# Weight sums of a seven-product down projection: accumulating transfers from POOL's queue in place of VectorE additions, with the products in another order

**Profile.** One profiled execution on the slowest core, in us unless ns is written; L12 is line 12 of the kernel. 1 busy time (PEld: TensorE's weight loads), 2 busy tenths in 40 slices (PEclk: granted clock), 3 DMA queues, 4 the chain that ended last, 5 costly groups with the idle time before them and its releaser, 6 DMA issues.

```text
span 1286.9 us, 23663 instructions
## 1 busy us (share of the span) xinstructions
PE 1231.6 (96%) x9878; PEld 1189.2 (92%) x9878; DVE 884.5 (69%) x1519; ACT 465.3 (36%) x578; POOL 241.3 (19%) x325
## 2 busy tenths in 40 slices
PE   5999998899999999999989899999999999999897
PEld 5979995578999999999989899999999999999897
DVE  5468897776365688566678864556666966656985
ACT  5242336652243234233233453334323432222432
POOL 1101002135223222122220220033222302122100
PEclk9999999999999999999989999999999999999997
DMA  6573312023043213323212332122322132321131
GB/s 222 166 126 134 130 34 81 1 88 114 1 154 99 84 49 135 110 85 99 83 66 73 104 132 99 66 98 67 115 92 89 66 132 83 99 83 66 66 105 67
DMA packets 36432, 121.05 MB, mean 94 GB/s; under 512 B 8968, under 2 KB 10312, under 8 KB 31976
## 3 DMA queue, kind: packets, MB, share of 16 engines
q1 hardware_dynamic: 31576, 107.68, 25.7%
q0 software_dynamic: 2048, 10.54, 2.4%
q10 hardware_dynamic: 2704, 1.35, 0.4%
HBM read 115.94 MB, written 3.61 MB: 93 GB/s over the span
## 4 chain that ended last, share of the span: by engine, by line
PE 79%; DVE 12%; issue 5%; ACT 2%; POOL 1%; DMA 0%; DVEq 0%; SPq 0%; ACTq 0%; POOLq 0%
PE ps L1546 12%; PE ps L1547 12%; PE ps L1549 12%; PE ps L1226 4%; PE ps L1571 4%; PE ps L1572 4%; PE ps L1573 4%; PE ps L1229 4%; PE ps L1227 3%; PE ps L1093 2%; PE ps L1094 2%; PE ps L1096 2%; DVE ul L2153 2%; PE ps L1498 2%; PE ps L1175 2%
## 5 line engine op out<-in xcount | busy, mean ns | idle before, releaser
L1546 PE MATMUL ps<-xh,uh 128*128 128x260 f32 x1408 | 368.5, 283 | 0.0
L1547 PE MATMUL ps<-xl,uh 128*128 128x260 f32 x1408 | 367.8, 283 | 0.0
L1549 PE MATMUL ps<-xh,ul 128*128 128x260 f32 x1408 | 282.7, 282 | 0.0
L1546 PEld LDWEIGHTS ps<-xh,uh 128*128 128x128 f32 x1408 | 265.6, 189 | 0.1
L1547 PEld LDWEIGHTS ps<-xl,uh 128*128 128x128 f32 x1408 | 265.0, 188 | 0.1
L893 ACT ACTIVATE uh<-rawb 128x1024 fp32r<-128x1024 f32 (+1 forms) x148 | 151.5, 1029 | 245.2 <-PE ps L1549 148.6
L1549 PEld LDWEIGHTS ps<-xh,ul 128*128 128x128 f32 x1408 | 216.8, 188 | 0.0
L2153 DVE TENSOR_TENSOR ul<-rawb,uh 128x1024 fp32r<-128x1024 f32 (+1 forms) x148 | 176.2, 1194 | 58.5 <-ACT uh L893 58.2
L1571 PE MATMUL ps<-h_ring,uh 128*128 128x260 f32 x560 | 161.5, 288 | 15.0 <-DVE res L2240 15.0
L1572 PE MATMUL ps<-h_ring,uh 128*128 128x260 f32 x560 | 160.5, 287 | 0.0
L1573 PE MATMUL ps<-h_ring,ul 128*128 128x260 f32 x560 | 160.3, 286 | 0.0
(11 more groups left out here) (360 smaller groups left out, 2242.9 us busy)
## 6 DMA issues: line engine op xcount, KB each, us to landing
rawb<-in_wblocks SPq DMA_DIRECT2D x120, 512.0 KB, 3.5
w_raw<-in_wstream SPq DMA_DIRECT2D x26, 1024.0 KB, 5.1
rawb<-in_wblocks SPq DMA_DIRECT2D x16, 384.0 KB, 3.6
res<-in_x_t SPq DMA_DIRECT2D x4, 520.0 KB, 7.8
out_y<-yt SPq DMA_DIRECT2D x8, 260.0 KB, 2.2
tab<-bias_by_distance SPq DMA_DIRECT2D x16, 128.0 KB
wor<-in_wstream SPq DMA_DIRECT2D x4, 512.0 KB, 5.8
wm<-in_sgu_w ACTq DMA_DIRECT2D x1, 512.0 KB, 3.4
```

The costliest lines, as they stand in the source:

```text
L1546: pe.matmul(out[h], wh, xh[:, k, cols], start=(k == 0), stop=False)
L1547: pe.matmul(out[h], wh, xl[:, k, cols], start=False, stop=False)
L1549: ins = pe.matmul(out[h], wl, xh[:, k, h * HT:(h + 1) * HT], start=False, stop=(k == 7))
```

**Timings so far.**

| | us |
|---|---|
| time, median of three runs | 1288.14 (1287.69 to 1289.79) |
| the profiled execution | 1288.63, its span 1286.9 |
| TensorE busy | 1231.6 (96%) |
| VectorE busy | 884.5 (69%) |
| ScalarE busy | 465.3 (36%) |
| POOL busy | 241.3 (19%) |
| mean granted TensorE clock | 0.985 of full speed |

**Reference program.**

```
def conv_ffn(hn, buf, w_up, cw, cb, w_down):
    g, u = split_cols(hn @ w_up, (D_FF, D_FF))          # D_MODEL 1024, D_FF 2816
    gc, new_buf = causal_dwconv(g, buf, cw, cb)
    return (jax.nn.gelu(gc) * u) @ w_down, new_buf
...
yp = yp + conv_ffn(rmsnorm(yp, norm_ffn[layer]), ...)[0]
```

**Patch.** The four sums of a down step are no longer formed by VectorE. POOL issues four transfers that add into their destination: block b2 from device memory onto b0 in place (T1, after P1's parts are made), b3 onto b2 in place (T3), then T3 onto a copy of b0 that an additional load has put into `t2s` (T2), and, after P6's parts are made, b1 onto `t2s` (T4). ScalarE's waits for a sum are now waits for such a transfer. The order of the products becomes P1, P2, Q5, P6, Q3, P7, Q4, and the loads of the blocks, with their waits, follow it.

```diff
-PRODUCTS = ("P1", "P2", "P6", "Q5", "P7", "Q3", "Q4")
+PRODUCTS = ("P1", "P2", "Q5", "P6", "Q3", "P7", "Q4")
...
+            def load_extra(d):
+                e, w = DOWN.index(d), 2 * width(d)
+                if e:
+                    sp.wait_ge(u_lo, U_LO + unit_of(DOWN[e - 1], "Q4") + 1)
+                sp.dma_start(t2s[:, 0:w], wblocks[block_index(d, 0), :, 0:w]).then_inc(ext_in, 16)
...
+                elif DS[d - 1][0] == "up":
+                    load_block(d, 0)
+                    load_block(d, 1)
+                    load_extra(d)
+                    load_block(d, 2)
+                    load_block(d, 3)
+                else:
+                    for b in (0, 3, 2, 1):
+                        load_block(d, b)
+                    load_extra(d)
...
-                if name in ("P6", "Q5"):
-                    act.wait_ge(t_dve, T_DVE + 2 * e + (1 if name == "Q5" else 2))
-                elif name in ("P7", "Q4"):
-                    act.wait_ge(t_late, T_LATE + 2 * e + (1 if name == "P7" else 2))
+                if name == "Q5":
+                    act.wait_ge(t1_in, T1_IN + 16 * e + 16)
+                elif name == "P7":
+                    act.wait_ge(t3_in, T3_IN + 16 * e + 16)
+                elif name in ("P6", "Q4"):
+                    act.wait_ge(t24_in, T24_IN + 32 * e + (16 if name == "P6" else 32))
...
-            def weight_sums(d):
-                e, w = DOWN.index(d), 2 * width(d)
-                dve.wait_ge(blk_in[2], BLK_IN[2] + 16 * LOADS[d, 2])
-                tt(rawb[0][:, 0:w], rawb[0][:, 0:w], rawb[2][:, 0:w], ALU.add).then_inc(t_dve, 1)
-                dve.wait_ge(blk_in[3], BLK_IN[3] + 16 * LOADS[d, 3])
-                dve.wait_ge(t_dve, T_DVE + 2 * e + 1)
-                tt(t2s[:, 0:w], rawb[0][:, 0:w], rawb[3][:, 0:w], ALU.add).then_inc(t_dve, 1)
...
-                if name == "P1":
-                    weight_sums(d)
-                elif name in ("P2", "P6") and DS[d][0] == "down":
-                    later_sum(d, name)
...
+            def first_sums(d):
+                e, w = DOWN.index(d), 2 * width(d)
+                add = lambda out, src: pool.dma_start(out[:, 0:w], src, accum_op=ALU.add)
+                pool.wait_ge(u_lo, U_LO + unit_of(d, "P1") + 1)
+                add(rawb[0], wblocks[block_index(d, 2), :, 0:w]).then_inc(t1_in, 16)
+                pool.wait_ge(blk_in[2], BLK_IN[2] + 16 * LOADS[d, 2])
+                pool.wait_ge(blk_in[3], BLK_IN[3] + 16 * LOADS[d, 3])
+                add(rawb[2], rawb[3][:, 0:w]).then_inc(t3_in, 16)
+                pool.wait_ge(t3_in, T3_IN + 16 * e + 16)
+                pool.wait_ge(ext_in, EXT_IN + 16 * e + 16)
+                add(t2s, rawb[2][:, 0:w]).then_inc(t24_in, 16)
+
+            def last_sum(d):
+                w = 2 * width(d)
+                pool.wait_ge(u_lo, U_LO + unit_of(d, "P6") + 1)
+                pool.wait_ge(blk_in[1], BLK_IN[1] + 16 * LOADS[d, 1])
+                pool.dma_start(t2s[:, 0:w], rawb[1][:, 0:w], accum_op=ALU.add).then_inc(t24_in, 16)
...
             def ffn_step(d):
...
                     states_out(d - 1)
+                if kind == "down":
+                    last_sum(d)
                 if g is not None and g % 2:
                     form_sums(layer, g)
+                if d + 1 in DOWN and DS[d + 1][1] == layer:
+                    first_sums(d + 1)
```

More of the change, by code:

```diff
@@ L146, with block_index @@
 LOADS = loads()
+def block_index(d, b):
+    return sum(len(blocks_of(e)) for e in range(d)) + blocks_of(d).index(b)
 DOWN = [d for d in range(NDS) if DS[d][0] == "down"]
@@ L471, in build_step @@
         ev_dve, EV_DVE = sc_free, 8
-        t_dve, T_DVE = cmp_done, 32
-        t_late, T_LATE = lg_done, 32
+        t1_in, T1_IN = kv_in[0], 64
+        t3_in, T3_IN = kv_in[1], 64
+        t24_in, T24_IN = kv_in[2], 64
+        ext_in, EXT_IN = p_done, 32
         hf_sum, HF_SUM = ix_done, 4
@@ L623, in _ @@
             load(13, 1)
-            def load_blocks(d):
[L627 to L645, removed]
@@ new lines, in block_free, with load_block @@
+            def block_free(d, b):
+                e = max(e for e in range(d) if b in blocks_of(e))
+                if DS[e][0] == "up":
+                    sp.wait_ge(u_lo, U_LO + FIRST[e] + b % 2 + 1)
+                elif b == 1:
+                    sp.wait_ge(t24_in, T24_IN + 32 * DOWN.index(e) + 32)
+                else:
+                    sp.wait_ge(u_lo, U_LO + unit_of(e, {0: "Q5", 2: "P7", 3: "Q3"}[b]) + 1)
+            def load_block(d, b):
+                kind, layer, f, _ = DS[d]
+                if kind == "up" and f < 2:
+                    sp.wait_ge(w_hi, (13, 25)[layer] + f)
+                    sp.wait_ge(w_lo, (13, 25)[layer] + f)
+                else:
+                    block_free(d, b)
+                w = 2 * width(d)
+                sp.dma_start(rawb[b][:, 0:w], wblocks[block_index(d, b), :, 0:w]).then_inc(blk_in[b], 16)
@@ new lines, in load_extra @@
+            def load_extra(d):
[3 more added lines that the diff above has]
+                sp.dma_start(t2s[:, 0:w], wblocks[block_index(d, 0), :, 0:w]).then_inc(ext_in, 16)
+            def load_blocks(d):
+                if DS[d][0] == "up":
+                    for b in blocks_of(d):
+                        load_block(d, b)
[5 more added lines that the diff above has]
+                    load_block(d, 3)
+                else:
+                    for b in (0, 3, 2, 1):
+                        load_block(d, b)
+                    load_extra(d)
@@ L667, in _ @@
             sp.wait_ge(u_lo, U_LO + unit_of(FFN_END[0], "Q5") + 1)
-            sp.wait_ge(t_late, T_LATE + 12)
+            sp.wait_ge(t24_in, T24_IN + 32 * 6)
             load(S0["in_c"], 0)
-            sp.wait_ge(u_lo, U_LO + unit_of(FFN_END[0], "Q3") + 1)
+            sp.wait_ge(u_lo, U_LO + unit_of(FFN_END[0], "P7") + 1)
             load(S0["in_c"] + 1, 1)
@@ L951, in down_squares @@
                 d = FFN_END[layer] - 1 + g // 2
-                act.wait_ge(ev_dve, EV_DVE + EV[d, "Q4" if g % 2 else "Q3"])
+                act.wait_ge(ev_dve, EV_DVE + EV[d, "Q4" if g % 2 else "P7"])
                 first = 4 * (g // 2) + 1 - g % 2
@@ L975, in ffn @@
                             if layer == 0 and j == 4:
-                                act.wait_ge(unit_mm, UNIT_MM + unit_of(d, "P7") + 1)
+                                act.wait_ge(unit_mm, UNIT_MM + unit_of(d, "Q3") + 1)
                                 split(S0["in_c"], 0)
@@ L2296, in ffn @@
                                 split(S0["in_c"], 0)
-                                dve.wait_ge(ev_dve, EV_DVE + EV[d, "Q3"])
+                                dve.wait_ge(ev_dve, EV_DVE + EV[d, "P7"])
                                 fill_in_c(4)
```

**After the run.** The edit cost 4.4% of the run time.

The changed kernel takes 1346.51 us (1341.85 to 1347.36) beside 1288.29 for the one before (medians of four runs each): ratio 1.0443 (95% interval 1.0417 to 1.0468), 58 us slower, and outside the range of the prediction.

What follows compares the result with a forecast made beforehand. The prediction took TensorE to bound the kernel; VectorE's relief -18, Q4's wait +13 and the transfers +11 summed to +6 us: 1294 us, range 1279 to 1318 (faster 0.31, within 0.2% 0.12, slower 0.57).

Steps and rivals of the forecast that it cites:

- The term that failed: Accumulating transfers in down steps: about 6 us per sum with issue, two in a row for T2, together about +11 us.
- three-pair steps: Down steps with three pairs: some 10 us between P1's parts and P6, so a wait of some 3 us.
- The slack: Time between P1's parts and P6 in a down step: some 14 us for four pairs, 10 for three.
- VectorE's relief, -18 us: Down steps: four additions per step leave VectorE; most of TensorE's 15 us of stops and the low clock vanish, about -18 us.
- Q4 behind P7, +13 us: Twelve down steps: Q4 accumulates in P7's banks and waits until VectorE has read P7, 1.1 us per step, +13 us.
- upper case: Transfers of 9 us each: all eight down steps that follow another stall 4 us or more, clock falls, 1320 us.
- The clock: Entering the second channel chunk: granted clock 0.81, then 0.84, about 3 us more per layer, expected to vanish with the stops.

**Why the prediction was wrong.**

**Main cause.** The accumulating transfers that replace VectorE's sums land too late, above all that for T2, which P6 needs. Without them, with order and loads as changed, the kernel takes 1287.9 us, ratio to the one before 1.0004 (0.9994 to 1.0013); with them 1346.5. They cost the whole 58.6 us. They are late because three of them (T1, T3, T2) stand end to end in POOL's queue between P1's weight parts and T2, 14.9 us in the second down step of layer 0, and because each moves its data at half the pace of a plain one (0.33 us against 0.16 for a 4096-byte packet). Either remedy takes most of it away: with T3 issued ahead of T1 1311.2 us, with plain transfers in place of accumulating ones 1302.2.

**The term that failed.** The prediction put the transfers at about 6 us each, two in a row ahead of T2, some waiting in the three-pair steps, +11 us in all; they cost 58.6. A single transfer was sized about right: 5.3 to 5.5 us to landing for 512 KB. The count was wrong. T3 does not depend on T1, but it was issued behind it in the same queue, and its packets began only as T1's ended, so it landed after 7.4 us and T2's second addition could be issued only then. From the issue of T1 to the last packet of T2 it was 14.58 us in that step; with T3 issued ahead of T1 it was 10.21, about the two transfers that were counted on. The slack was forecast as some 14 us for four pairs and some 10 for three. An estimate from the traces bears the first out: without the transfers 16.6 us pass in that step between P1's parts and P6's start, of which 3.35 are needed behind T2's last packet, so 13.3 are left. Three transfers exceed that, and in the three-pair steps, where they took 10.9 to 11.7 us, also the 10 forecast there. The prediction also stopped at P6: in the changed kernel the stops ahead of P6 are 20.2 us, but another 22.4 stand ahead of Q3 and P7 (4.3 of them in layer 0's last step, where a stop stands without the transfers too). VectorE works in order, and additions of finished products wait behind low parts whose data is missing: P6's addition, for which P7 waits, stands behind Q4's low parts and so behind T4, which is issued only after P6's parts. With each addition put ahead of the low parts, P7's stops fell from 13.0 to 0.1 us, while TensorE then waited for the weight parts themselves; the kernel took 1334.8 us.

**VectorE's relief, -18 us.** Mechanism right, size nearly, as far as it can be counted: no run leaves the sums out in the old order. With the transfers left out in the new order, so that VectorE forms no sums and nobody waits for them, 11 of the 16.8 us of stops (the new ones ahead of Q4 not counted) and 3.8 of the 7.1 us of slower products went, about -15. What stayed, 5.85 us, is a stop in layer 0's last step, where VectorE waits for POOL to finish parts of the next stage's input before it can add products; that is no matter of sums. In the changed kernel itself the relief cannot be seen: VectorE waits where it used to work.

**Q4 behind P7, +13 us.** Right: without the transfers TensorE stops 15.7 us for it, 1.04 us in eight steps (1.1 forecast) and about 1.85 in the four where VectorE makes low parts of activations and weights between P7's end and its addition. What the prediction did not see is that this order lives on the relief: with VectorE still forming the sums, the new order takes 1326.4 us, 39 more than the old one. So the parts do not add as the prediction took them to; taken one after the other they are: order +39, sums off VectorE -38.5, transfers +58.6.

**The rivals.** The forecast's upper case, 9 us per transfer and 1320 us, had a longer transfer and stops in eight steps; there were shorter transfers, one more in the chain and stops in all twelve. In the four steps behind an up step, where the prediction assumed enough time, POOL came to the transfers only after copies that wait for VectorE; starting them ahead of the copies was worth another 8.5 us (1311.2 to 1302.7). More traffic as such is not the main cause: the kernel of 1302.7 us moves the same bytes as the changed one.

**The clock.** Of the 58 us, 14 are products that ran slower around the stops: a granted clock of 0.80 in the mean over the last step of layer 0, where TensorE was busy 17.7 of 26 us. The stretches granted the lower of the two levels, 1.2 GHz or half of full speed, add up to 44.4 us between the first and the last down product, 13.7 before and 6.8 with the transfers left out. Half of that, 22, 7 and 3 us, is about what the products took longer in these kernels (21.0, 7.1 and 3.3). The prediction had seen such stretches in the kernel before and counted only on their end.

**What to carry to other kernels.**

When work moves from an engine to a queue, count the transfers that stand in that queue between the first input and the need, independent ones too, at their landing times; an order of issue by need alone was worth 35 us here. An engine that works in order passes the lateness of one input to all that stands behind it, so the trace shows the wait at an innocent instruction: follow what its engine was idle for. And test an order of work together with the load it was meant for: here the new order made the kernel 39 us slower with the old load, while the new order and the lighter load together left its time as it was. What the new order costs against the old one under the lighter load was not measured.

**What the runs showed of the hardware.**

An accumulating transfer moves at half the pace: the packet records of the changed kernel show a median of 0.33 us for a 4096-byte packet on POOL's queue and 0.16 us for one of the plain loads, and 512 KB took 2.8 to 4.7 us from first to last packet. With the accumulation taken out of the same transfers the median on POOL's queue was 0.16 us too. The Trainium skill's page "Collectives: The Full Stack" (The bandwidth ceiling: the fold count and why AG ≠ RS ≠ AR) says of ReduceScatter, whose additions are made in the transfer engines, that not the addition costs time but the second source that has to be read, and gives AllGather's measured speed as 1.93 times that of ReduceScatter. The ratio in these traces is near it, about 2.06 (0.328 to 0.159 us); that the second read is the reason here, no run shows.

Issuing is dearer too: POOL spent 0.85 to 0.90 us on an accumulating transfer in the changed kernel and 0.53 to 0.54 on a plain one with the accumulation taken out (the twelve T4 transfers of each). In the second down step of layer 0 the first packet came 1.57 us after the start of T1's issue, and 2.1 us for T2's.

Two transfers issued 0.6 us apart on POOL's queue were moved one after the other: in that step the second one's packets began at 495.83, when the first's last were ending at 496.15, and in each of the twelve steps T3's first packet came 0.2 to 0.4 us before T1's last one ended.
